# Sums of squares in front of every two weighted sums; logarithm, root step and tanh behind the second of every two exponentials

**Profiler page.** One profiled execution on the slowest core, in us unless ns is written; L12 is line 12 of the kernel. 1 busy time (PEld: TensorE's weight loads), 2 busy tenths in 40 slices (PEclk: granted clock), 3 DMA queues, 4 the chain that ended last, 5 costly groups with the idle time before them and its releaser, 6 DMA issues.

```text
span 2370.8 us, 52310 instructions; the slowest of 8 cores (2361.8 to 2370.8 us)
## 1 busy us (share of the span) xinstructions
PE 2001.9 (84%) x16752; PEld 1148.2 (48%) x16914; DVE 1353.4 (57%) x3298; ACT 1567.3 (66%) x2117; POOL 151.8 (6%) x282
## 2 busy tenths in 40 slices
PE   2688989858889888888988988888898888889999
PEld 1333333326456446545645654554565456554444
DVE  2668878886556565555656556565555665443121
ACT  2777777744777777777777777777777777891000
POOL 1110000000000000100000010001000001000000
PEclk8899989979999999999999999999999999999999
DMA  6461211002000200200020020002000001333775
GB/s 135 174 87 32 43 30 34 23 23 19 4 8 6 24 6 8 24 6 8 6 24 8 6 26 6 6 8 22 8 9 6 6 6 23 64 99 113 233 236 186
DMA packets 102930, 106.57 MB, mean 45 GB/s; under 512 B 53731, under 2 KB 87948, under 8 KB 102668
## 3 DMA queue, kind: packets, MB, share of 16 engines
q1 hardware_dynamic: 45772, 69.13, 9.5%
q0 software_dynamic: 52288, 17.30, 7.2%
q10 hardware_dynamic: 4608, 16.78, 1.7%
HBM read 86.93 MB, written 33.57 MB: 51 GB/s over the span
## 4 chain that ended last, share of the span: by engine, by line
PE 53%; ACT 18%; issue 15%; DVE 9%; DMA 3%; another core or an unknown queue 1%; DVEq 1%; ACTq 1%; POOL 0%; SPq 0%; POOLq 0%
PE ps L559 14%; ACT pt L722 11%; PE ps L524 9%; PE ps L593 9%; PE ps L491 8%; PE ps L473 5%; ACT rq L687 2%; PE ps L418 2%; DVE uu L818 1%; PE ps L439 1%; PE ps L482 1%; DVE uu L810 1%; DMA xa<-x 1%; ACT a L671 1%
## 5 line engine op out<-in xcount | busy, mean ns | idle before, releaser
L722 ACT ACTIVATE pt<-ps 128x1024 bf16<-128x1024 f32 (+3 forms) x1152 | 1046.5, 954 | 249.3 <-PE ps L525 247.3
L559 PE MATMUL ps<-Vh,pt 128*128 128x129 bf16 x8448 | 590.3, 221 | 25.7 <-DVE pt L992 16.0
L559 PEld LDWEIGHTS ps<-Vh,pt 128*128 128x128 bf16 x8448 | 512.1, 98 | 147.0 <-issue 113.9
L524 PE MATMUL ps<-qT,kT 64*128 64x512 bf16 (+3 forms) x1152 | 373.6, 365 | 152.3 <-ACT pt L722 131.3
L525 PE MATMUL ps<-qT,kT 64*128 64x512 bf16 (+3 forms) x1152 | 378.1, 369 | 0.0
L491 PE MATMUL ps<-wvg,xT 128*128 128x256 bf16 x2048 | 304.7, 277 | 12.5 <-DVE gf L889 6.9
L473 PE MATMUL ps<-xT,wqk 128*128 128x512 bf16 x951 | 253.3, 385 | 10.9 <-ACT rq L682 4.3
L524 PEld LDWEIGHTS ps<-qT,kT 64*128 64x128 bf16 x1152 | 86.0, 93 | 342.0 <-issue 330.8
L992 DVE TENSOR_TENSOR pt<-pt,biasT 128x512 bf16<-128x512 bf16 (+1 forms) x312 | 178.6, 584 | 116.8 <-ACT pt L722 115.7
L491 PEld LDWEIGHTS ps<-wvg,xT 128*128 128x128 bf16 x2048 | 173.0, 99 | 106.0 <-issue 89.1
L593 PE MATMUL ps<-wo,mixc 128*128 128x512 bf16 x1003 | 220.1, 379 | 1.3 <-issue 0.3
(11 more groups left out here) (102 smaller groups left out, 2141.1 us busy)
## 6 DMA issues: line engine op xcount, KB each, us to landing
xa<-x SPq DMA_DIRECT2D x16, 1024.0 KB, 5.9
mixc<-mixscr SPq DMA_DIRECT2D x8, 2048.0 KB, 14.2
xres<-x SPq DMA_DIRECT2D x32, 512.0 KB, 7.8
out<-ores ACTq DMA_DIRECT2D x32, 512.0 KB, 5.8
mixscr<-ylb SPq DMA_DIRECT2D x64, 128.0 KB, 1.9
mixscr<-yat SPq DMA_DIRECT2D x64, 128.0 KB, 1.9
wl<-w_in POOLq DMA_DIRECT2D x16, 256.0 KB, 6.5
wqk<-w_in POOLq DMA_DIRECT2D x16, 256.0 KB, 8.2
```

The lines of the kernel that those rows point to most:

```text
L524: e.matmul(ps[:, b, c0:512], kT[h % 2][0:64, kb * 128:(kb + 1) * 128], qT[h % 2][0:64, qc * 512 + c0:(qc + 1) * 512], start=True, stop=True)
L559: r = e.matmul(ps[:, 4 + a // 3, o0:o0 + 129], pt[f % NPT][:, comp, j * 128:(j + 1) * 128], Vh[h % 2][:, kb, 0:129], start=(kb == 0 and a ...
L722: e.activation(out=pt[g % NPT][:, :, c0:512], in_=ps[:, b:b + 2, c0:512], func=AF.Exp).then_inc(sem["a_exp"], 1)
```

**Timings so far.**

| | before |
|---|---|
| time, median of 3 runs | 2374.94 us (2373.56 to 2378.61) |
| the profiled execution: time, span | 2372.36 us, 2370.8 us |
| busy: TensorE, ScalarE, VectorE | 84%, 66%, 57% of the span |
| chain that ended last: PE, ACT, issue, DVE | 53%, 18%, 15%, 9% |
| exponentials of scores (L722), 1152 | 1046.5 us busy, idle before them 249.3 us, 247.3 behind scores |
| first score matmul (L524), 1152 | idle before them 152.3 us, 131.3 behind exponentials |
| q/k projection (L473) | idle before it 10.9 us, 4.3 behind the logarithm |
| logarithm (L682), 128 | 76.5 us busy, idle before it 129.9 us, 102.9 behind L482 |

**Reference program.**

```python
z = jnp.einsum("bsd,de->bse", rms_norm(x, norm_gain), w_in)
...
q = rms_norm(zq, q_norm_gain)      # over 64 elements of each component
k = rms_norm(zk, k_norm_gain)
...
p1 = softmax(where(mask, q1 k1^T * scale + bias, NEG_INF))
p2 = softmax(where(mask, q2 k2^T * scale + bias, NEG_INF))
att = (p1 - lam * p2) @ v
...
y_att = rms_norm(att, subln_gain) * (1 - lam_init) * silu(g_att)
out = x + concat(y_lru, y_att) @ w_out
```

**Patch.** In the slots for fills, ss moves from the odd step of its pair of slots to the even one behind it, so that it comes in front of two weighted sums and no longer behind two. On ScalarE, logarithm, root step and tanh are done only behind the exponential of an odd step; the logarithm one step behind its ss, the root step two steps after that, the tanh one step behind its projection. VectorE writes q and k two steps later, and its loop is one step longer.

```diff
--- before.py
+++ after.py
@@ -76,15 +76,16 @@
 
 
 
+
     rows = []
     for u in range(16):
         rows.append([("qk", u, 0, 4), ("qk", u, 4, 8)])
         if u >= 1:
-            rows.append([("ss", u - 1)])
+            rows.append([("",), ("ss", u - 1)])
     for w in range(16):
         rows += [[("vg", w, 0, 4), ("vg", w, 4, 8)], [("vg", w, 8, 12), ("vg", w, 12, 16)]]
         if w == 0:
-            rows.append([("ss", 15)])
+            rows.append([("",), ("ss", 15)])
     due = sorted(((last_step(p) + YLAG[p]) % NST, p) for p in range(8))
     slot, turn = {}, {}
     for i in range(1, NST, 2):
@@ -708,10 +709,6 @@
                     if t >= 2:
                         e.wait_ge(sem["v_ot"], 4 * (t - 1))
                     e.activation(out=accs[t % 2][:, 774:1032], in_=ps[:, 6, 0:258], func=AF.Copy).then_inc(sem["a_acc"], 1)
-                h, i = divmod(g - 1, NST)
-                squared = 0 <= h < 7 and SLOT.get(i, ("",))[0] == "ss"
-                if squared:
-                    ln(h + 1, SLOT[i][1])
                 if g < NG:
                     qc, kb = STEPS[g % NST]
                     b = (g % 2) * 2
@@ -720,11 +717,17 @@
                     if g >= NPT:
                         e.wait_ge(sem["p_pv"], g - NPT + 1)
                     e.activation(out=pt[g % NPT][:, :, c0:512], in_=ps[:, b:b + 2, c0:512], func=AF.Exp).then_inc(sem["a_exp"], 1)
-                if squared:
-                    rsq(h + 1, SLOT[i][1])
-                h, i = divmod(g - 2, NST)
-                if 0 <= h < 7 and SLOT.get(i, ("",))[0] == "vg" and SLOT[i][3] == 16:
-                    tanh_g(h + 1, SLOT[i][1])
+
+                if g % 2 == 1:
+                    h, i = divmod(g - 3, NST)
+                    if 0 <= h < 7 and SLOT.get(i, ("",))[0] == "ss":
+                        rsq(h + 1, SLOT[i][1])
+                    h, i = divmod(g - 1, NST)
+                    job = SLOT.get(i, ("",)) if 0 <= h < 7 else ("",)
+                    if job[0] == "ss":
+                        ln(h + 1, job[1])
+                    elif job[0] == "vg" and job[3] == 16:
+                        tanh_g(h + 1, job[1])
             for tb in range(32):
                 e.wait_ge(sem["v_o"], 2 * (tb + 1))
                 r0 = ORDER[tb // 4] * 512 + (tb % 4) * 128
@@ -993,7 +996,7 @@
                                 ).then_inc(sem["v_b"], 1)
 
             running = []
-            for g in range(NG + 4):
+            for g in range(NG + 5):
                 if g - 3 in CHUNK_END:
                     acc_evict(CHUNK_END[g - 3])
                 if g - 1 in Y_STEP:
@@ -1008,7 +1011,7 @@
                     bias_factor(g - 1)
                 if job[0] == "qk" and job[3] == 8:
                     z_square(h + 1, job[1])
-                h, i = divmod(g - 3, NST)
+                h, i = divmod(g - 5, NST)
                 job = SLOT.get(i, ("",)) if 0 <= h < 7 else ("",)
                 if job[0] == "ss":
                     qk_write(h + 1, job[1])
```

**Predicted.** TensorE and ScalarE run almost level in the attention loop, so their handover order decides. +67 us for the units, less 20 to 25 us for the tanh, gave about +45 us: 2420 us, between 2385 and 2450; slower 0.82.

**Effect.** Change in run time: +2.1%.

| | before | after |
|---|---|---|
| time, median of 4 runs each | 2376.78 us | 2423.85 us (2423.25 to 2427.29) |
| ratio, 95% interval | | 1.0206 (1.0186 to 1.0226) |
| profiled execution: time, span | 2372.36, 2370.8 us | 2423.25, 2421.7 us |
| waits of TensorE's fills for the logarithm | 4.3 us | 133.2 us |
| idle before first score matmuls, behind exponentials | 131.3 us | 49.0 us |

The change makes the kernel 2.1% slower, about 49 us (2423.85 us against 2374.94 us, the median of the other three runs of before).

The account below looks back on a forecast made before the run.

Parts of the forecast that it names:

- The bank's wait: Heads 1 to 7, fill behind each sum of squares: TensorE stands about 1.3 us until the logarithm frees PSUM bank 7.
- The relief: ScalarE, attention loop: logarithm and root step no longer delay the two exponentials releasing the next scores, worth about 0.6 us.
- The net of the two: Bank's wait less relief: about 0.7 us, less at diagonal steps; taken as 0.6 us times 112 units, +67 us.
- The way to the other side: Bank's wait mostly replaces TensorE's waits for exponentials; ss pairs level, tanh's gain remains, 2350 us; faster given 0.13.
- The tanh's move: ScalarE: the 0.41 us tanh leaves mid-pair for idle time behind both exponentials; 0.28 us times 112, 20 to 25 counted.
- the rest of the kernel is unchanged: Everything outside the bank's wait, the relief and the tanh's move: claimed unchanged, with no term in the sum.

**Why the prediction was right, and where it was not.**

The main cause of the slowdown is the wait of TensorE's fills for the logarithm that reads PSUM bank 7. These waits went from 4.3 to 133.2 us; with the logarithm put one exponential forward and nothing else moved, the changed kernel fell from 2423.85 to 2323.08 us, and with VectorE reading the bank in its place to 2318.82 us. The prediction named this mechanism, and its sum, +45 us, stands against +49 us measured. That they are so close is partly luck: two of its terms were off, in opposite directions.

The bank's wait was put at about 1.3 us per unit (one of the 112 sums of squares with its projections), from the 0.55 us to the first exponential, two exponentials of 1.94 us and a logarithm of 0.60 us. A steady stretch shows 1.28 us. This step held. Over the 105 units in steps 0 to 71 of a head the waits are 112.2 us, 1.07 us each: 0.25 to 0.8 us in six of a head's fifteen (three of them at diagonal steps, with a shorter exponential), and 2.70 us in the first, where a table load stands in front of the logarithm. The other 21.0 us stand where a head goes over from q/k to v/gate.

The relief was put at about 0.6 us per unit: logarithm and root step would no longer delay the exponentials that release the next scores. In steps 0 to 71 the waits of first score matmuls for exponentials fell from 63.3 to 4.6 us, 0.56 us per unit (in the whole kernel from 131.3 to 49.0 us). This step held too.

The net of the two was taken as 0.6 us per unit after an allowance for the diagonal steps, 67 us for 112 units and so 63 for these 105. It came out at 52.9 us (0.50 us each), lower clock included, for which the sum had no term. This term was too large by about a sixth.

The way to the other side, that the bank's wait would mostly replace waits that TensorE had anyway, was true in part: in steps 0 to 71, 58.7 us of waits for exponentials went as 107.9 us of waits for the logarithm came. It was no replacement one for one.

The tanh's move was counted at 20 to 25 us, 0.28 us each. Steps 80 to 143 gave back 27.1 us over 98 tanhs, which is 0.28 us each. This step held too, and moving the tanh alone shows the same 27 us in these steps.

What failed is the sentence that the rest of the kernel is unchanged. Where a head goes over from q/k to v/gate, the change puts the first tanh ahead of the last logarithm. ScalarE then switches tables three times, not once: 28 loads of 1.28 us in the loop, not 14. One fill there waits 3.00 us, and TensorE comes out of it at its lower clock. These eight steps cost 25.4 us more than before. With that one tanh put behind the last logarithm and the rest as changed, these steps took 77.3 us, not 119.9 (94.5 before), and the kernel 2383.96 us, 40 us less. With VectorE reading the bank, the 28 loads stayed and the steps took 94.7 us, which points to the longer hold of the bank as the larger part of what the loads cost; no run separates the two. So the total came out near the forecast because the units' net cost in steps 0 to 71 was set too high (63 us against 53) and a cost of 25 us, of which the sum held 4 for the seven units there, was not seen.

The order in which the fills share bank 7 could be read from the source before any run; so could the order of tanh and logarithm where a head goes over from q/k to v/gate, and the trace of before shows one table load per head at the logarithm and one at the tanh.

**What to carry to other kernels.**

When an operation moves later in its engine's queue, list what it releases: a reader of a shared PSUM bank holds up every writer behind it, and queueing it behind two operations adds their whole length to the hold. Free the bank first (an earlier read, or a copy by another engine) and put only the work on the copy into the idle time. When functions of ScalarE are reordered, follow the order through the seams between stages as well as inside the steady loop, and count the table loads on either side.

**What the runs showed of the hardware.**

A wait of 3.00 us in an otherwise dense TensorE stretch was followed by scores of 0.60 to 0.63 us instead of 0.39: the granted clock fell within the wait, was at 0.50, the lower of its two levels, from 1328.4 to 1333.2 us, and was 0.80 over the 17.1 us around it. Over the attention loop the clock was 0.99 before, 0.97 with 133 us of waits for the bank, and 0.96 with 176 us. Two table loads of 1.28 us so cost far more than their length: with the tanh moved so that they fell away, that stretch was 6.1 us shorter. A table load of 1.28 us followed an exponential after 0.01 us and was followed by the tanh after 0.02 us.
